# Gate modulation rows summed on VectorE instead of TensorE, and the order of the modulation chunks that follows from it

## The diff under test

The chunks of `g1` and `g2` become `late 8` to `late 15`; VectorE sums them as it sums the others, and TensorE's strips and ScalarE's copies are gone. The second norm's chunks (`late 0` to `late 7`) are all read in the `u` pieces, `g1`'s (`late 8` to `late 11`) behind the keys' norm, `g2`'s (`late 12` to `late 15`) in heads 4 to 6. Each sum has its own buffer where two are alive at once, some other buffers move, and the ring's plan follows.

```diff
-CHUNKS += [("u", 1), ("late", 0), ("u", 2), ("u", 3), ("late", 1)]
-CHUNKS += [("late", 2), ("kv", 0), ("kv", 1), ("late", 3), ("kv", 2), ("kv", 3)]
-CHUNKS += [("late", j) for j in range(4, 8)] + [("q", j) for j in range(2)] + [("own", j) for j in range(3 * NB)]
+CHUNKS += [("u", 1), ("late", 0), ("late", 1), ("u", 2), ("late", 2), ("u", 3)]
+CHUNKS += [("late", 3), ("late", 4), ("late", 5), ("kv", 0), ("late", 6), ("late", 7), ("kv", 1), ("kv", 2)]
+CHUNKS += [("late", 8), ("kv", 3)] + [("late", j) for j in range(9, 12)]
+CHUNKS += [("q", j) for j in range(2)] + [("own", j) for j in range(3 * NB)]
 for _h in range(HEADS):
     CHUNKS += [("gate", 2 * _h), ("gate", 2 * _h + 1)]
-    if _h == 1:
-        CHUNKS += [("row", 0), ("row", 1)]
-    if _h >= 2:
-        CHUNKS += [("row", _h)]
+    CHUNKS += [("late", j) for j in {4: (12,), 5: (13, 14), 6: (15,)}.get(_h, ())]
...
-JOINS = {("own", 2): 10, ("own", 3): 8, ("own", 8): 9, ("row", 0): 3, ("row", 1): 4, ("gate", 4): 12,
-         ("gate", 5): 13, ("gate", 10): 5, ("branch", 0): 11,
+JOINS = {("own", 2): 10, ("own", 3): 8, ("own", 8): 9, ("gate", 3): 3, ("gate", 4): 4, ("gate", 5): 12,
+         ("gate", 6): 13, ("gate", 10): 5, ("branch", 0): 11,
...
-LEAVES = {("gate", 1): 8, ("gate", 2): 9, ("gate", 6): 10, ("gate", 8): 12, ("row", 4): 13, ("branch", 1): 11}
+LEAVES = {("gate", 1): 8, ("gate", 2): 9, ("gate", 6): 10, ("gate", 8): 12, ("gate", 10): 13, ("branch", 1): 11}
...
-        macc = at("macc", 193, [P, DB])
+        macc = [at(f"macc{g}", kb, [P, DB]) for g, kb in enumerate((193, 193, 193, 195, 193, 112, 114, 156))]
...
 (TensorE, u pieces)
                     late_columns(0)
+                if s == 5:
+                    late_columns(1)
...
 (TensorE, keys)
-                    if part == 0 and sub == 1:
-                        late_columns(1)
+                    if part == 0 and sub < 2:
+                        late_columns(2 + sub)
...
-            late_columns(2)
             pe.wait_ge(s_kn, 1)
...
-            late_columns(3)
...
-            def gate_strips(m):
-                g, kh = divmod(m, 2)
-                place = arrived(pe, "row", m)
...
-                strips(bank(7), place, kh).then_inc(s_used, 1)
-
             def gate_row_sum(g):
-                pe.wait_ge(s_rcp, g + 1)
-                mmul(bank(7), ones, lrow2[g % 2][:, :], start=True, stop=True).then_inc(s_rsum, 1)
+                pe.wait_ge(s_lacc, 5 + g)
+                if g:
+                    pe.wait_ge(s_rtaken, g)
+                else:
+                    pe.wait_ge(s_zhy, 1)
+                mmul(bank(7), ones, macc[4 + g][:, :], start=True, stop=True).then_inc(s_rsum, 1)
...
-                if h == 1:
-                    gate_strips(0)
-                if h:
-                    gate_strips(h)
...
 (ScalarE)
-            def strips_out(g):
...
-                copy(lrow2[g % 2][:, :], bank(7)).then_inc(s_rcp, 1)
...
                 if t == 0:
-                    act.wait_ge(s_lacc, 2)
+                    act.wait_ge(s_lsum, 4)
                     act.wait_ge(s_kfold, 1)
...
-            act.wait_ge(s_lsum, 4)
-            act.dma_start(xo_t[:, :], xown).then_inc(s_xown, 16)
...
-                if h % 2:
-                    strips_out(h // 2)
...
                 if h == 5:
...
+                    act.wait_ge(s_l2, 1)
+                    act.wait_ge(s_rsum, 1)
+                    act.dma_start(xo_t[:, :], xown).then_inc(s_xown, 16)
...
 (VectorE)
-                if s in (1, 2, 4, 7):
-                    late((1, 2, 4, 7).index(s), macc)
+                if s:
+                    late(s - 1)
+                if s == 7:
+                    late(7)
...
 (VectorE: sh2 and aff2 move from behind the late chunks to ahead of the keys' norm)
-            for m in range(4, 8):
-                late(m, macc)
...
+            for m in range(8, 12):
+                late(m)
...
                 cf_taps(4)
+                for m in {4: (12,), 5: (13,), 6: (14, 15)}.get(h, ()):
+                    late(m)
```

More of the change, by code:

```diff
@@ L250, in layer_program @@
         qsq = at("qsq", 22, [P, DB])
-        qT = at("qT", 156, [P, NB, P])
+        qT = at("qT", 197, [P, NB, P])
         ksq = at("ksq", 158, [P, DB])
@@ L269, in layer_program @@
         z_hi = {b: at(f"z_hi{b}", kb, [P, NB, P], F32R) for b, kb in ((Z_A, 62), (Z_CF, 66), (Z_NA, 36), (Z_HY, 64))}
-        lrow2 = [at(f"lrow2_{i}", kb, [P, DB]) for i, kb in enumerate((197, 158))]
         a_b = [at(f"a_b{i}", kb, [P, KEYS]) for i, kb in enumerate((14, 56))]
@@ L275, in layer_program @@
         a_pt = at("a_pt", 188.5, [P, KEYS])
-        lnt = at("lnt", 112, [P, 4, P])
-        lnq = at("lnq", 114, [P, NB, P])
+        lnt = at("lnt", 158, [P, 4, P])
+        lnq = at("lnq", 195, [P, NB, P])
         modr = at("modr", 169, [P, 4, DB])
@@ L334, in layer_program @@
         s_lsum = sem("s_lsum")
-        s_rcp = sem("s_rcp")
         s_rsum = sem("s_rsum")
@@ L339, in layer_program @@
         s_csg = sem("s_csg")
-        s_csl = sem("s_csl")
         s_cs = sem("s_cs")
@@ L509, in chunk_load @@
                     sp.wait_ge(s_qtr, 1)
-                elif CHUNKS[n] == ("row", 0):
+                elif CHUNKS[n] == ("gate", 3):
                     sp.wait_ge(s_prod, NBLK)
@@ L515, in chunk_load @@
                     sp.wait_ge(s_utr, NBLK)
-                elif CHUNKS[n] == ("gate", 4):
+                elif CHUNKS[n] == ("gate", 5):
                     sp.wait_ge(s_hy, 1)
@@ L741, in late_columns @@
                     o = 5 * HALF + 2 * (4 * g + i)
-                    mm = mmul(ps[:, o:o + 2], macc[:, i * P:(i + 1) * P], ones[:, 0:2], start=True, stop=True)
+                    mm = mmul(ps[:, o:o + 2], macc[g][:, i * P:(i + 1) * P], ones[:, 0:2], start=True, stop=True)
                 mm.then_inc(s_lsum, 1)
@@ L957, in values, with gate_row_sum @@
                 mm.then_inc(s_av, 1)
-            def gate_strips(m):
-                g, kh = divmod(m, 2)
-                place = arrived(pe, "row", m)
-                if m == 0:
-                    pe.wait_ge(s_zhy, 1)
-                    pe.wait_ge(s_csl, 1)
-                if kh == 0 and g:
-                    pe.wait_ge(s_rtaken, g)
-                strips(bank(7), place, kh).then_inc(s_used, 1)
-            def gate_row_sum(g):
-                pe.wait_ge(s_rcp, g + 1)
-                mmul(bank(7), ones, lrow2[g % 2][:, :], start=True, stop=True).then_inc(s_rsum, 1)
+            def gate_row_sum(g):
+                pe.wait_ge(s_lacc, 5 + g)
+                if g:
+                    pe.wait_ge(s_rtaken, g)
+                else:
+                    pe.wait_ge(s_zhy, 1)
+                mmul(bank(7), ones, macc[4 + g][:, :], start=True, stop=True).then_inc(s_rsum, 1)
             def inverse():
@@ L1131, in sin @@
                 func(f_h[:, :], f_a[:, :], ACT.Sin).then_inc(s_fsin, 1)
-            def strips_out(g):
-                act.wait_ge(s_used, rank(WHERE["row", 2 * g + 1], read_by_pe))
-                if g >= 2:
-                    act.wait_ge(s_rsum, g - 1)
-                copy(lrow2[g % 2][:, :], bank(7)).then_inc(s_rcp, 1)
             def row_out(g):
@@ L1483, in token_scale @@
                    ALU.mult).then_inc(s_cy, 1)
-            nc.vector.memset(csp[:, :, 1:2], 0.0).then_inc(s_csl, 1)
             def own_tokens():
@@ L1495, in own_tokens, with late @@
                 ts(ho[:, :, HALO + P:OWN], ho[:, :, HALO + P:OWN], vcol("halo", 1), None, ALU.mult).then_inc(s_ho, 1)
-            def late(m, acc):
+            def late(m):
                 g, kh = divmod(m, 2)
+                acc = macc[g]
                 place = arrived(dve, "late", m)
-                if kh == 0 and g:
-                    dve.wait_ge(s_lsum, g)
+                if kh == 0 and g in (1, 2, 4):
+                    dve.wait_ge(s_lsum, (0, 1, 2, 0, 3)[g])
                 for k in range(4):
@@ L1584, in _ @@
             signal(s_kfold)
+            dve.wait_ge(s_lsum, 4)
+            own.mark(tt(sh2[:, :], ps[:, 5 * HALF:5 * HALF + 2 * KT:2], vcol("bmod", 3 * KT, KT), ALU.add))
+            tt(aff2[:, :], ps[:, 5 * HALF + 2 * KT:5 * HALF + 4 * KT:2], vcol("bmod", 4 * KT, KT),
+               ALU.add).then_inc(s_mod1, 1)
+            own.wait()
+            dve.wait_ge(s_mod1, 1)
+            own.done(stt(out=aff2[:, :], in0=aff2[:, :], scalar=1.0, in1=vcol("g2", 0, KT), op0=ALU.add,
+                         op1=ALU.mult))
             for t in range(KEYT):
@@ L1884, in _chunks @@
             c = _rows(w_mod[:, late[i // 2]:late[i // 2] + HALF], 4 * h, 4)
-        elif kind == "row":
-            c = _rows(w_mod[:, late[4 + i // 2]:late[4 + i // 2] + HALF], 4 * h, 4)
         elif kind == "u":
```

## The computation

```python
mx = (jax.nn.silu(c) @ w_mod[l] + b_mod[l])[:, None, :]
sh1, sc1, g1, sh2, sc2, g2 = jnp.split(mx, 6, axis=-1)
hx = modulate(rmsnorm(x, g_norm1[l]), sh1, sc1)
px = hx @ w_in[l]
...
x = x + g1 * x_mix
x = x + g2 * swiglu(modulate(rmsnorm(x, g_norm2[l]), sh2, sc2), w_ffn_in[l], w_ffn_out[l])
```

## Baseline

| | |
|---|---|
| median of 3 runs | 575.68 us |
| fastest run | 575.37 us |
| profiled execution | 576.19 us |
| its span, slowest core | 574.4 us |
| spans of the 8 cores | 570.0 to 574.4 us |
| PE busy | 549.7 us (96%) |
| DVE busy | 402.3 us (70%) |
| ACT busy | 216.5 us (38%) |
| POOL busy | 100.7 us (18%) |
| HBM read | 124.85 MB |

### One profiled run, no edit

One profiled execution on the slowest core, in us unless ns is written; L12 is line 12 of the kernel. 1 busy time (PEld: TensorE's weight loads), 2 busy tenths in 40 slices (PEclk: granted clock), 3 DMA queues, 4 the chain that ended last, 5 costly groups with the idle time before them and its releaser, 6 DMA issues.

```text
span 574.4 us, 6542 instructions; the slowest of 8 cores (570.0 to 574.4 us)
## 1 busy us (share of the span) xinstructions
PE 549.7 (96%) x2512; PEld 390.3 (68%) x2512; DVE 402.3 (70%) x616; ACT 216.5 (38%) x256; POOL 100.7 (18%) x75
## 2 busy tenths in 40 slices
PE   2989999999999999989999999999999899999996
PEld 1334676768888888849888755455568666888885
DVE  3286968656659999243699888841229997988984
ACT  5564614200000020043110144444457567677762
POOL 0042033422342535000000100073080000000000
PEclk9999999999999999999999999999999999999999
DMA  8996552120411320669883599998769999999920
GB/s 230 331 346 221 137 203 74 73 74 0 152 74 70 146 74 0 219 183 310 273 288 128 179 313 350 339 338 270 268 241 306 348 340 347 346 343 330 335 124 37
DMA packets 21265, 125.80 MB, mean 219 GB/s; under 512 B 2161, under 2 KB 4337, under 8 KB 7410
## 3 DMA queue, kind: packets, MB, share of 16 engines
q1 hardware_dynamic: 19504, 120.62, 61.1%
q10 hardware_dynamic: 1730, 4.76, 2.9%
HBM read 124.85 MB, written 0.52 MB: 218 GB/s over the span
## 4 chain that ended last, share of the span: by engine, by line
PE 85%; DVE 8%; DMA 3%; ACT 2%; issue 1%; POOL 0%; SPq 0%; DVEq 0%; ACTq 0%; POOLq 0%
PE ps L746 15%; PE ps L748 15%; PE ps L747 15%; PE ps L838 11%; PE ps L887 8%; DVE raw_lo L1755 3%; PE ps L613 3%; PE ps L635 2%; PE ps L929 2%; PE ps L643 2%; PE ps L955 2%; DMA xr<-in_xc 2%; PE ps L696 2%; PE ps L697 1%; PE ps L905 1%
## 5 line engine op out<-in xcount | busy, mean ns | idle before, releaser
L1755 DVE TENSOR_TENSOR raw_lo<-raw,raw_hi 128x2048 fp32r<-128x2048 f32 x41 | 93.7, 2291 | 9.2 <-ACT raw_hi L1115 8.0
L1115 ACT ACTIVATE raw_hi<-raw 128x2048 fp32r<-128x2048 f32 x41 | 78.5, 1914 | 16.6 <-PE ps L748 16.6
L838 PE MATMUL ps<-raw,ho 128*128 128x512 f32 x144 | 66.0, 601 | 1.9 <-DMA raw<-in_w 1.9
L746 PE MATMUL ps<-h_hi,whi 128*128 128x512 f32 x128 | 52.2, 407 | 1.3 <-DVE h_lo L1434 0.7
L838 PEld LDWEIGHTS ps<-raw,ho 128*128 128x128 f32 x144 | 26.1, 190 | 37.7 <-issue 33.3
L748 PE MATMUL ps<-h_hi,wlo 128*128 128x512 f32 x128 | 49.9, 390 | 0.0
L747 PE MATMUL ps<-h_lo,whi 128*128 128x512 f32 x128 | 49.8, 389 | 0.0
L887 PEld LDWEIGHTS ps<-ho,raw 128*128 128x128 f32 x384 | 47.1, 190 | 3.8 <-issue 3.8
L887 PE MATMUL ps<-ho,raw 128*128 128x130 f32 (+1 forms) x384 | 47.5, 282 | 0.0
L746 PE MATMUL ps<-whi,h_hi 128*128 128x512 f32 x112 | 43.7, 390 | 0.0
L748 PE MATMUL ps<-whi,h_lo 128*128 128x512 f32 x112 | 43.6, 389 | 0.0
(11 more groups left out here) (252 smaller groups left out, 1019.3 us busy)
## 6 DMA issues: line engine op xcount, KB each, us to landing
raw<-in_w SPq DMA_DIRECT2D x99, 1024.0 KB, 11.0
mod_w<-in_w SPq DMA_DIRECT2D x8, 1024.0 KB, 20.9
xr<-in_xc SPq DMA_DIRECT2D x8, 512.0 KB, 13.0
a_b<-in_bias ACTq DMA_DIRECT2D x8, 320.0 KB, 9.7
xr<-in_xc SPq DMA_DIRECT2D x1, 1024.0 KB, 12.3
modr<-in_gbias ACTq DMA_DIRECT2D x1, 1024.0 KB, 14.2
w_sb<-in_w SPq DMA_DIRECT2D x1, 768.0 KB, 10.5
ho<-in_xc SPq DMA_DIRECT2D x1, 632.0 KB, 14.6
```

What stands on the lines that cost most here:

```text
L746: mmul(o, a_hi, b_hi, start=start, stop=False)
L838: mm = mmul(o, x[:, k0 + k, :], place[:, k * width:(k + 1) * width], start=start and k == 0, stop=stop and k == n - 1)
L1115: return nc.scalar.activation(o, i, f, **kw)
L1755: tt(raw_lo[SLOT[WHERE[kind, i]]][:, :], place[:, :], hi_place(kind, i)[:, :].bitcast(F32), ALU.subtract).then_inc(s_lod, 1)
```

## Expected

TensorE was taken as the limit in the eight heads: 575.7 us less 8.3 us of strips plus a 2.5 us hold-up gives 569.9 us. Predicted 569.8 us, 8 times in 10 between 566.0 and 573.8 us.

## Measured

The kernel now needs 1.0% more time.

The changed kernel takes 582.15 us against 575.99 us before, measured side by side: 1.0105 times the time, with a 95% interval of 1.0083 to 1.0126. It is about 1% slower. The forecast was 569.8 us, and the range ended at 573.8 us. Two of the five executions of either kernel ran slow, at 602 to 668 us, and stay out of the comparison.

A forecast was written before the change was run, and what follows sets the result against it.

The forecast's parts named there:

- One hold-up of 2.5 us, at head 7's second gate chunk (`gate 15`): Head 7: the load needs the buffer of `late 14`, lands at 414.7 us, wanted at 412.7 us; 2.5 us charged.
- About 2.8 us of VectorE for each late chunk, with those of heads 4 and 5 fitting into its idle time: VectorE: eight more chunks, about 2.8 us each; head 6's pair takes 5.7 us of 7.3 us idle.
- A load takes at least 5.4 us, and 5.4 us was charged: Head 7's second gate chunk: `late 14` read until 409.3 us, plus 5.4 us to land, gives 414.7 us.
- The branch chunks behind `gate 15` in time, and the later stages as much earlier as the heads end: After the heads: branch chunks come about in time; branch and feed-forward stages start as much earlier as the heads end.
- All 8.3 us of the strips on the path: Heads: TensorE's strips of the `row` chunks, between matmuls without a gap, all lie on the path: -8.3 us.
- The way to a slower kernel, about 579 us,: Hyena pieces, key and value stage: ring hold-ups with median landings of 13.7 us, not 5.4 us, cost over 11 us.
- the very ring that had been named: The chunk ring: loads reuse buffers that VectorE must first finish reading; charged 2.5 us in head 7.

The follow-up runs named there:

- the corrected plan: The changed kernel with only the buffer plan told when VectorE really reads `late 12` to `late 15`: 571.68 us, 0.993 times the kernel before.

## Afterwards

### Why the prediction was wrong

The forecast was 569.8 us (its terms add up to 569.9 us), a saving of 8.3 us of TensorE work less one hold-up of 2.5 us; the kernel took 582.15 us against 575.99 us before.

**The main cause** is the one that the forecast counted once and too small: weight chunks that load into buffers which VectorE has yet to empty. With nothing altered but the buffer that each load takes, the same sums and loads ran in 571.68 us, 10.5 us less and faster than before. In the changed kernel `gate 12` waits for the buffer of `late 12` and `gate 15` for that of `late 14`, and TensorE stood for 3.6 and 3.1 us on core 1, the slowest.

- **One hold-up of 2.5 us, at head 7's second gate chunk (`gate 15`).** This is the step that failed. The mechanism and that place were right: TensorE waited 3.1 us there on the slowest core. But the same reuse was not followed back one round, to `gate 12` behind `late 12`, where it waited 3.6 us.
- **About 2.8 us of VectorE for each late chunk, with those of heads 4 and 5 fitting into its idle time.** Failed for `late 12`: its first step took 4.36 us instead of 0.49 us, as GpSimd was in the middle of a subtraction of 4.50 us, and the chunk was held for 7.8 us. The hole at `gate 12` needed both the buffer and this. Read in 2.8 us, `late 12` would have been left at 383.5 us, and a load of 7.1 us from there ends at 390.6 us, while TensorE was ready for `gate 12` at 392.0 us; this is an estimate from core 1's rows, and no run left that subtraction out. Two chunks in head 6 took 6.0 us against 5.7 us forecast.
- **A load takes at least 5.4 us, and 5.4 us was charged.** The shortest landing was used for the likeliest case. From the last step on `late 14` to the product on `gate 15` it was 6.1 us on core 1. From the end of `late 12` to the product on `gate 12` it was 5.0 us on core 0 and 7.1 us on core 1, and the metric takes the slower one.
- **Not in the forecast: the clock.** Behind each hole the granted clock fell to its lower level on the four slow cores, and on core 1 four products took 6.4 and 6.1 us instead of 3.7 us, 5.2 us in all. With idle products put in the holes the clock stayed up and the heads of the slow cores became 3.5 us shorter, but half of that was lost behind them, and the time fell only from 582.15 to 580.93 us, as the loads were still late. The fall follows from the late loads: with the buffers put right the clock was 1.00 in the heads of every core.
- **The branch chunks behind `gate 15` in time, and the later stages as much earlier as the heads end.** Failed. `branch 2` was split from 424.0 us on instead of 416.7 us, so GpSimd's last subtraction ran beside VectorE's in the branch stage, a chain of VectorE work: 143.3 to 144.7 us from the heads' end to the end instead of 141.3 us. With the buffer plan corrected and those two subtractions taken out, it was 141.2 us again and the kernel took 569.94 us. The Trainium skill says in "SBUF — State Buffer", section "🔬 SBUF: two separate sides", that a GpSimd instruction and a VectorE instruction with two inputs in SBUF, or in a mode that uses two ports, take a common pair of ports by an exclusive lock for a whole instruction; the trace agrees: in the kernel with the corrected plan an instruction of 0.78 us on VectorE, begun 0.35 us after GpSimd's subtraction, was drawn out to 4.81 us until just behind GpSimd's end.
- **All 8.3 us of the strips on the path.** True only together with the moved loads. With the strips cut down in the kernel before and nothing else changed, it took 576.22 us: TensorE then waited 3.55 us for a gate chunk in a stretch in which the DMA share was 1.00 at 336 GB/s. With the change's loads and the corrected plan the heads took 103.1 us on the best cores instead of 110.1 us, 7.0 of the 8.3 us; 0.65 us went to a wait for VectorE's taps, 0.87 us to one for ScalarE.
- **The way to a slower kernel, about 579 us,** was seen in late loads for the Hyena pieces and the keys' stage. Those stages held: the heads began at 319.2 to 322.3 us, against 318.6 to 323.0 us before. The hold-ups came in the heads instead, in the very ring that had been named. The price there, over 11 us, does not follow from the landings given for it: 13.7 us in place of 5.4 us adds 8.3 us to the 2.5 us, 10.8 us together. That the measured time lies near that figure is luck.

The sum for core 1, the slowest in both profiled executions: the heads 110.1 to 115.1 us (+5.0), what follows them 141.3 to 143.8 us (+2.5), the start 323.0 to 320.7 us (-2.3), together 574.4 to 579.6 us. In the heads the 8.3 us saved stand against 6.8 us of waiting for loads and 5.2 us at the low clock, which leaves 1.3 us of the 5.0 to smaller waits (0.75 us for ScalarE, 0.7 us for VectorE's taps).

Even with the buffers put right the heads take 103.1 us on some cores and up to 105.7 us on others. The trace shows why: TensorE waits for one more gate chunk, `gate 14`, which loads into the buffer of `late 13`, not at all on the best cores and for 2.52 us on the worst. What stays open is why the same load lands sooner on one core than on another, and how the time divides between the late loads and the fallen clock, as no run kept the clock up without adding work for TensorE or moving the loads.

### What to carry to other kernels

When a reader of a ring of buffers moves from one engine to another, write down for each load which chunk held its buffer and when that chunk's new reader is done; here the choice of buffers alone was worth 10.5 us, more than the work that was moved. Work taken off the limiting engine is worth only what the next limit leaves: with the DMA share at 1.00, the wait for a load, the slower clock behind it and a smaller wait for ScalarE gave nearly all of it back. Work given to VectorE next to GpSimd instructions that read two tensors has to be costed with up to the whole GpSimd instruction added.

### What the runs showed of the hardware

- The cores of a pair do not end together. In three executions of the changed kernel that took 581 to 582 us exactly one core of each pair 0-1, 2-3, 4-5, 6-7 ended at 578 to 580 us and its partner at 570 to 572 us, and which one it was changed from run to run. In the profiled one the four slow cores were already behind at the first load: their first product came 6.4 to 7.2 us after the start, that of their partners after 4.8 to 5.4 us. The product on `gate 12` came 5.0 us after its buffer fell free on core 0 and 7.1 us on core 1. The Trainium skill, in "HBM Reference", section "Specifications (TRN2)", says that two cores share the bandwidth of one memory domain; the pairs seen here agree, while that it is the cause of the different landings was not tested.
- The length of a hole alone does not tell whether the clock falls. On core 3 the products on `gate 12` took their usual time behind a wait of 1.49 us, and those on `gate 15` took 5.40 us behind one of 1.52 us; on core 0 those on `gate 12` took 3.67 us behind one of 1.42 us, and on core 5 those on `gate 15` took 5.40 us behind one of 1.43 us.
- VectorE's `TENSOR_SCALAR` on 128x512 floats, with one tensor in SBUF read and one written, was held up by a GpSimd subtraction as fully as a subtraction of its own: 4.36 us instead of 0.49 us.
